# Layer 2's projections: the mLSTM gate rows before the values and output gates, their scans beside those, and the first split of `wo2` in the regular flow

### What is the reference?

```python
p = h @ w_in
mq, mk, mv, mo, mi, mf, dq, dk, dv = split(p)          # 8 matrices, mi and mf only 4 wide
q_m, k_m = split(silu(causal_dwconv([mq, mk])))
ig = mi + gb[:4]                                       # [4 heads, 512]
lf = log_sigmoid(mf + gb[4:])
# mLSTM: needs cumsum(lf), a running maximum of ig - cumsum(lf), and q_m, k_m, mv
hm = rmsnorm(mlstm(q_m, k_m, mv, ig, lf)) * norm_g * sigmoid(mo)
lam = exp(sum(lq1 * lk1)) - exp(sum(lq2 * lk2)) + 0.2
od = rmsnorm(diff_attention(dq, dk, dv, lam)) * 0.8
x = x + g1 * ([hm, od] @ w_out)
x = x + g2 * peer(...)                                 # gathers 16 experts x 8 heads for each token
```

### What does the change do?

The gate panel (14) goes between panels 9 and 10. Its rows get scratch space outside `over2`: `ig` and `lf` in spent rows of `rowb`, `bb` in a free end of `big2`, and one piece of `cols` for both `tmpr` and `MMr`; the row of ones becomes a broadcast column. VectorE's and ScalarE's work on the gate rows is issued ahead of the fence, among the panels 10 to 13, as are the three small steps for `lam` and the scaled norm row `dg8`. The loops over the panels now do the split of `wo2`'s first panel during panel 13, where before it stood behind the fence. The product of `mo` with the norm row keeps its place behind the last eviction, straight ahead of the fence.

```diff
-        ig, lf, bb, MMr, tmpr, onesrow = (over2[0:4, i * 512:(i + 1) * 512] for i in range(6))
+        ig, lf, bb = rowb[0:4, 0:512], rowb[0:4, 512:1024], big2[0:4, 16400:16912]
+        MMr = tmpr = cols[0:4, COFF["reset"][0]:COFF["reset"][0] + 512]
...
-        order += [("w2", i) for i in range(15)] + ...
+        order += [("w2", i) for i in (*range(10), 14, *range(10, 14))] + ...
...
 # TensorE: panel 14 after "mv"
+                if name == "mv":
+                    pv = panel("w2", 14)
+                    for g in range(2):
+                        projT(sb_, pv, g * 128, 128, ("mg", g), "mg", [(0, TX)])
+                    panel_done("w2", 14)
...
 # VectorE
-            for i in range(10, 14):
-                panel("w2", i)
-            (mo * mng, then fence(5))
+            panel("w2", 14)
+            (sums for lam, dg8)
             V.wait_ge(*at["mm", "mg", 1, 0])
             (ig and lf out of PSUM)
+            panel("w2", 10)
+            (lam)
             V.wait_ge(*at["mg_a", 0])
             e.scalar_tensor_tensor(out=lf, in0=lf, scalar=0.0, in1=tmpr, ...)
-            e.memset(onesrow, 1.0).then_inc(*V.mark())
-            e.tensor_tensor_scan(bb, onesrow, lf, 0.0, ALU.mult, ALU.add).then_inc(*V.mark())
+            e.tensor_tensor_scan(bb, ones[0:4, 0:1].to_broadcast([4, 512]), lf, 0.0, ALU.mult, ALU.add).then_inc(*V.mark())
             (ig - bb, running maximum, signs)
-            remainders(unit["wo2", 0])
+            for i in range(11, 14):
+                panel("w2", i)
+            (mo * mng, then fence(5))
             V.wait_ge(*at["ml_c", 0])
             e.tensor_copy(ac, PS[0][:, 0:16]).then_inc(*V.mark("ml_b", "a"))
-            (sums for lam, lam, dg8)
...
 # ScalarE
+            panel("w2", 14)
+            (exp for lam)
+            (abs, exp, ln of the gate rows)
             (panels 10 to 13 with their evictions, then fence(5))
-            rounded(unit["wo2", 0])
-            (abs, exp, ln of the gate rows)
             A.wait_ge(*at["ml_b", "a"])
             e.activation(emc, PS[0][:, 16:32], ACT.Exp).then_inc(*A.mark("ml_b2", "e"))
-            (exp for lam)
```

More of the change, by code:

```diff
@@ L385, in build @@
             order += ([("ada", i)] if i < 24 else []) + [f]
-        order += [("w2", i) for i in range(15)] + [("wo2", i) for i in range(4)] + [("wq", i) for i in range(8)]
+        order += [("w2", i) for i in (*range(10), 14, *range(10, 14))] + [("wo2", i) for i in range(4)] + [("wq", i) for i in range(8)]
         slot_of = {o: n for n, o in enumerate(order)}
@@ L1465, in vector_program @@
                                   ).then_inc(*V.mark("ev_v", *key))
-            for i in range(10, 14):
-                panel("w2", i)
[L1468 to L1471, removed]
+            panel("w2", 14)
+            e.tensor_tensor_reduce(out=lt, in0=row("lq1"), in1=row("lk1"), scale=1.0, scalar=0.0, op0=ALU.mult, op1=ALU.add,
+                                   accum_out=ls[:, 0:1]).then_inc(*V.mark())
+            V.wait_ge(*V.last)
+            e.tensor_tensor_reduce(out=lt, in0=row("lq2"), in1=row("lk2"), scale=1.0, scalar=0.0, op0=ALU.mult, op1=ALU.add,
+                                   accum_out=ls[:, 1:2]).then_inc(*V.mark("lam", 0))
+            e.tensor_scalar(dg8, row("dng"), 0.8, None, ALU.mult).then_inc(*V.mark())
             V.wait_ge(*at["mm", "mg", 1, 0])
@@ L1478, in vector_program @@
                             ).then_inc(*V.mark("mg", "mg", 1, 0))
+            panel("w2", 10)
+            V.wait_ge(*at["lam_e", 0])
+            e.tensor_tensor(ls[:, 2:3], ls[:, 1:2], ls[:, 0:1], ALU.subtract).then_inc(*V.mark())
+            V.wait_ge(*V.last)
+            e.tensor_scalar(ls[:, 2:3], ls[:, 2:3], -0.2, None, ALU.add).then_inc(*V.mark())
             V.wait_ge(*at["mg_a", 0])
             e.scalar_tensor_tensor(out=lf, in0=lf, scalar=0.0, in1=tmpr, op0=ALU.min, op1=ALU.subtract).then_inc(*V.mark())
-            e.memset(onesrow, 1.0).then_inc(*V.mark())
             V.wait_ge(*V.last)
-            e.tensor_tensor_scan(bb, onesrow, lf, 0.0, ALU.mult, ALU.add).then_inc(*V.mark())
+            e.tensor_tensor_scan(bb, ones[0:4, 0:1].to_broadcast([4, 512]), lf, 0.0, ALU.mult, ALU.add).then_inc(*V.mark())
             V.wait_ge(*V.last)
@@ L1492, in vector_program @@
             e.tensor_scalar(MMr, MMr, -1.0, None, ALU.mult).then_inc(*V.mark("mg", "rows"))
-            remainders(unit["wo2", 0])
+            for i in range(11, 14):
+                panel("w2", i)
+            mng = row("mng").rearrange("p (o c) -> p o c", o=1).to_broadcast([128, 4, 512])
+            V.wait_ge(*at["ev_a", "mo", 1, NT - 1])
+            e.tensor_tensor(mo, mo, mng, ALU.mult).then_inc(*V.mark())
+            fence(5)
             V.wait_ge(*at["ml_c", 0])
             e.tensor_copy(ac, PS[0][:, 0:16]).then_inc(*V.mark("ml_b", "a"))
[L1496 to L1505, removed]
             def head_norm(i):
@@ L2071, in scalar_program @@
                 panel("w2", i)
[L2072 to L2076, removed]
-            rounded(unit["wo2", 0])
+            panel("w2", 14)
+            A.wait_ge(*at["lam", 0])
+            e.activation(ls[:, 0:2], ls[:, 0:2], ACT.Exp).then_inc(*A.mark("lam_e", 0))
             A.wait_ge(*at["mg", "mg", 1, 0])
@@ L2085, in scalar_program @@
             e.activation(tmpr, tmpr, ACT.Ln, bias=1.0).then_inc(*A.mark("mg_a", 0))
+            for i, name, dst, fn in ((10, "dv", dv, ACT.Copy), (12, "mo", mo, ACT.Sigmoid)):
+                for g in range(2):
+                    panel("w2", i + g)
+                    evict_rows((name, g), dst, CW * g, fn=fn)
+            fence(5)
             A.wait_ge(*at["ml_b", "a"])
             e.activation(emc, PS[0][:, 16:32], ACT.Exp).then_inc(*A.mark("ml_b2", "e"))
-            A.wait_ge(*at["lam", 0])
-            e.activation(ls[:, 0:2], ls[:, 0:2], ACT.Exp).then_inc(*A.mark("lam_e", 0))
             def head_norm(i):
```

### What did one profiled run look like?

The page is one execution under the profiler, slowest core; times in us unless marked ns, Lnnn a source line. Parts: engine busy times, 40 slices in busy tenths (PEclk is TensorE's granted clock), DMA queues, the critical chain, the costliest instruction groups (busy, mean ns, idle before and its releaser), DMA issues.

```text
span 2525.4 us, 31183 instructions
## 1 busy us (share of the span) xinstructions
PE 2186.3 (87%) x12384; PEld 1605.6 (64%) x12384; DVE 1411.5 (56%) x2860; ACT 630.4 (25%) x1054; POOL 878.5 (35%) x822
## 2 busy tenths in 40 slices
PE   7996778999997996668997996889978999988887
PEld 6885476988987895447776885546767855521111
DVE  3328446677645523675478989788997623410000
ACT  3123332232233313232211110436111134410000
POOL 0005000000000000000016656666656767777774
PEclk8997888999998998779998998989989999999999
DMA  4110013544421221002259999989999999999997
GB/s 170 67 51 1 1 67 145 197 169 176 172 91 61 84 100 50 1 1 84 69 182 358 387 413 353 350 311 376 385 359 408 419 419 418 419 419 419 420 420 322
DMA packets 146481, 587.92 MB, mean 233 GB/s; under 512 B 16272, under 2 KB 16400, under 8 KB 133664
## 3 DMA queue, kind: packets, MB, share of 16 engines
q0 software_dynamic: 110592, 402.70, 40.1%
q1 hardware_dynamic: 34560, 176.70, 18.5%
q10 hardware_dynamic: 1184, 6.53, 0.6%
HBM read 582.19 MB, written 3.67 MB: 232 GB/s over the span
## 4 chain that ended last, share of the span: by engine, by line
DVE 17%; PE 12%; DMA 10%; POOL 7%; issue 5%; ACT 1%; DVEq 0%; POOLq 0%; ACTq 0%
DVE cols L1801 8%; POOL big L2342 5%; DMA big<-vtab,big 5%; PE ps L988 4%; DMA hres<-vtab,big 3%; PE ps L938 2%; DMA big<-utab,cols 2%; POOL hres L2342 1%; PE ps L512 1%; PE ps L925 1%; PE ps L513 1%; PE ps L514 1%; DVE big L1619 1%; DVE big L1625 1%; DVE cols L1621 1%
## 5 line engine op out<-in xcount | busy, mean ns | idle before, releaser
L925 PE MATMUL ps<-rowb,raw 128*128 128x256 f32 x2048 | 463.9, 387 | 32.8 <-DMA raw<-ucols 17.4
L925 PEld LDWEIGHTS ps<-rowb,raw 128*128 128x128 f32 x2048 | 392.0, 194 | 101.8 <-ACT Aj L2172 17.8
L988 PE MATMUL ps<-big,cols 128*32 128x512 f32 x1380 | 370.5, 622 | 34.6 <-DMA big<-vtab,big 27.2
L2342 POOL DMA_INDIRECT big<-vtab,big x345 | 335.3, 972 | 127.2 <-issue 87.3
L2247 POOL TENSOR_TENSOR small<-small,cols 128x1 f32<-128x1 f32 (+3 forms) x33 | 25.4, 769 | 980.8 <-DVE small L1373 402.0
L2342 POOL DMA_INDIRECT big<-utab,cols x144 | 175.1, 1216 | 125.5 <-DVE big L1801 44.1
L988 PEld LDWEIGHTS ps<-big,cols 128*32 128x32 f32 x1380 | 67.3, 110 | 234.1 <-DMA big<-vtab,big 164.3
L1801 DVE CUSTOM_DVE_ANT_0 cols<-big 128x1024 f32<-128x1024 f32 x144 | 176.7, 1227 | 45.2 <-DMA big<-utab,cols 28.7
L2172 ACT ACTIVATE Aj<-ps 128x512 f32<-128x512 f32 x64 | 67.8, 1065 | 405.0 <-PE ps L925 405.0
L512 PE MATMUL ps<-xhb,whb 128*128 128x512 f32 x400 | 161.7, 404 | 5.2 <-DVE xlb L1087 5.1
L513 PE MATMUL ps<-xhb,wlb 128*128 128x512 f32 x400 | 159.0, 398 | 0.0
(11 more groups left out here) (375 smaller groups left out, 4542.2 us busy)
## 6 DMA issues: line engine op xcount, KB each, us to landing
raw<-ucols SPq DMA_DIRECT2D x128, 512.0 KB, 6.8
raw<-ff SPq DMA_DIRECT2D x32, 1024.0 KB, 4.9
raw<-w SPq DMA_DIRECT2D x24, 1024.0 KB, 4.8
raw<-ada SPq DMA_DIRECT2D x24, 1024.0 KB, 4.8
raw<-wo SPq DMA_DIRECT2D x8, 1024.0 KB, 4.8
raw<-wq SPq DMA_DIRECT2D x8, 1024.0 KB, 4.8
big<-vtab,big POOLq DMA_INDIRECT x345, 12.5
out<-hres SPq DMA_DIRECT2D x7, 512.0 KB, 7.4
```

The source lines that it names most:

```text
L925: ins = e.matmul(PS[b][:, c:c + 256], lhsT=un[j % NU][:, k, :], rhs=h2T[k // 4][:, k % 4, :], start=(k == 0), stop=(k == 7))
L988: ins = e.matmul(PS[hf][32 * j:32 * j + 32, :], lhsT=win[:, c0:c0 + 32], rhs=gs[i][:, hf * 512:(hf + 1) * 512], start=(m == 0), stop=(m == ...
L2342: e.indirect_dma_start(gs[i], None, utab if st == "U" else vtab, bass.IndirectOffsetOnAxis(ap=idx, axis=0)).then_inc(sems[f"l_g{i}"], 16)
```

### What were the times without the change?

| what | value |
|---|---|
| time, median of 3 (lowest to highest) | 2527.63 us (2526.95 to 2534.14) |
| profiled execution, time and span | 2527.24 us, 2525.4 us |
| TensorE busy, VectorE busy, ScalarE busy, GpSimd busy | 87%, 56%, 25%, 35% |
| 870.0 to 981.5 us (projection): TensorE busy, granted clock | 111.50 of 111.50 us, 1.00 |
| 981.5 to 996.0 us (gate rows): TensorE busy, granted clock | 1.28 of 14.50 us, 0.67 |
| 996.0 to 1125.0 us (mixers): TensorE busy, granted clock | 86.55 of 129.00 us, 0.69 |
| split of a panel: ScalarE L1840, VectorE L1033 | 1.91 us, 2.29 us |
| VectorE's subtractions for panels 13 and 14 start at | 950.18 and 961.54 us, 11.36 us apart |
| gate rows: out of PSUM on VectorE, log-sigmoid on ScalarE | 981.91 to 983.30 us, 983.77 to 988.27 us |
| the rest of the gate rows on VectorE, two scans in it | 988.30 to 994.23 us |

### What was predicted before the run?

The prediction took matmuls to bound layer 2's projection and the gate rows' chain the stretch before the mixers. Saving 10.8 us (15.3 to 4.5) plus about 1 us of clock, it forecast 2516.0 us, range 2511.5 to 2519.5.

### Faster or slower?

New time over old: 0.9972, so close to no change.

| what | before | after |
|---|---|---|
| median of 16 runs each (lowest to highest) | 2527.60 us (2523.96 to 2536.63) | 2521.87 us (2515.02 to 2526.61) |
| ratio after to before | | 0.9972, 95% interval 0.9961 to 0.9982 |
| profiled execution, time and span | 2527.24 us, 2525.4 us | 2521.78 us, 2520.0 us |
| last projection matmul ends | 981.80 us | 985.28 us |
| handover: from there to the mLSTM's first VectorE step | 17.34 us, to 999.14 | 7.58 us, to 992.86 |

The kernel is faster, by 0.28% in this comparison, which is about 7 us with an interval of 4.5 to 9.9 us. The spans of the two profiles differ by 5.4 us: +3.5 ahead of the handover, -9.8 in it, +1.9 in the mixers, -1.0 behind them. The +3.5 is +4.23 up to the first matmul of layer 2's projection and -0.75 in the projection.

A forecast was written before the change was run, and what follows sets the result against it.

The forecast's parts named there:

- That TensorE would wait 2.9 us for an eviction and the product of the output gates: After layer 2's last projection matmul: 0.42 us to the product's start, product 2.29, handovers about 0.2, 2.9 in all.
- That the first mLSTM matmul would come 1.6 us behind the first transpose, so 4.5 us instead of 15.3 and 10.8 saved: At the handover: transposes 0.98 us, VectorE's copy at once, matmul 0.53 after it; 4.5 us instead of 15.3.
- That a shorter idleness would keep part of the first matmuls at full speed, worth 1 us: At the mLSTM's start: with about 3 us of TensorE idleness, part of the first matmuls at 2.4 GHz, about 1 us.
- That no split would hold TensorE up, with 1 us to spare: In layer 2's projection: panel 11's split done in about 10.3 us against 11.36 per panel; stall none or under 1 us.
- That the mixers and everything behind them would just follow earlier: After the handover: all 15.27 us before the mLSTM's first matmul are on the path, since everything after follows behind.

### Why the forecast had the mechanism and overstated the gain

The main cause of the measured gain: between layer 2's last projection matmul and the mLSTM's first step on VectorE, the handover, the kernel before needed 17.34 us, most of it the gate rows' chain (out of PSUM, log-sigmoid on ScalarE, two scans) with TensorE idle; the changed kernel needs 7.58 and 7.59 us in its two profiles, 9.8 less. With the gate rows moved alone it was 9.69 us, with only the split of `wo2`'s first panel (ScalarE's rounding, VectorE's subtraction) moved 15.86, so the gate rows carry most of it. Measured on the whole time the gain is 0.28% (0.18% to 0.39%) in one comparison and 0.43% (0.27% to 0.59%) in a second one of the same kernel: 7 and 11 us, where 11.6 were forecast.

**That TensorE would wait 2.9 us for an eviction and the product of the output gates:** right. It waited 2.85 us, for a product that took 2.29.

**That the first mLSTM matmul would come 1.6 us behind the first transpose, so 4.5 us instead of 15.3 and 10.8 saved:** this step failed. It came 2.66 us behind it, 5.50 us after the last projection matmul, and 9.8 were saved. The transposes were quicker than taken (0.63 us at the full clock, where 0.98 had been read at half of it), but VectorE's copy behind them was followed by a table load of 1.28 us on ScalarE, ahead of the small Exp that the matmul waits for. In the kernel before, that load ran in the shadow of the scans, at 988.28, and the forecast took its 0.53 us between copy and matmul from there. Moving the Exp and Ln ahead of the Sigmoids left the Sigmoid's table in place at the fence. With one spare Exp ahead of the fence the load ran under the product, and the handover was 5.92 us instead of 7.58: 1.28 less by the load and 0.38 by a quicker first matmul. The Trainium skill, "ScalarE: Activation LUTs", section "What ACT_TABLE_LOAD costs", gives about 1283 ns for the load and about 1380 ns more for a drain. The trace agrees with the first figure, 1.28 us; of the second it shows nothing: the load began 0.10 us behind the copy it waited for, and the Exp 0.02 us behind the load. So the measured 1.3 us counts.

**That a shorter idleness would keep part of the first matmuls at full speed, worth 1 us:** this step failed too. The clock fell at 989.0 us, 3.7 us behind the last projection matmul, and the first mLSTM matmul took 2.04 us as before. It was the idleness: with TensorE's gaps filled by spare matmuls the clock held, and the same work took 1.09 us. The table load has a share in this too: with the load out of the way by the spare Exp, the matmul came ahead of the fall, 4.2 us behind the projection, and took 1.66 us, so 0.4 of the forecast 1 us was there. The Trainium skill, "TensorE: Matmul & The Clock Gate", Part 1, says that the default state is throttled and activity releases it; the rows of both kernels agree: the clock was at 2.4 GHz through the busy projection and fell at 986.4 us before, 4.6 us into TensorE's idleness, and at 989.0 us after, with eight small transposes as its only work in 3.7 us.

**That no split would hold TensorE up, with 1 us to spare:** right, with more to spare. The forecast put the late split's end 10.3 us behind the gate panel (its terms add up to 10.2), and it came after 8.8, 2.6 us ahead of the panel's end. The small Exp for `lam` had loaded Exp's table before, so that ScalarE's log-sigmoid took 3.2 us instead of 4.5.

**That the mixers and everything behind them would just follow earlier:** not quite. The mixers took 138.3 us in one profile of the changed kernel and 136.0 in another, with the same VectorE work. The longer one goes with a lower mean clock of TensorE, 0.68 against 0.71, and over all eight profiles, of six kernels with the same mixers, they run from 136.0 at 0.71 to 141.0 at 0.64. This can give 2 us of the 9.8 back, or nothing. It isn't the new place of the gate rows in memory: with the gate rows moved and the split left, the mixers took 136.4 us, as before.

**The range, 2511.5 to 2519.5 us:** too narrow. The median was 2521.87 us, 5.9 over the 2516.0 forecast. The two profiled executions lie at the medians of their kernels (2527.24 and 2521.78 us), so their stages can be set against the forecast: 1.0 us too little in the handover, where the table load was left out, 1.0 for the bonus of clock, 1.9 in the mixers and 3.5 ahead of the handover, less 1.0 behind the mixers, 6.4 in all. The two failed steps are thus 2.0 of it. The largest part, 3.5, comes from ahead of layer 2's projection, where the instructions of both kernels are the same, and it didn't come again: the changed kernel started the projection's first matmul at 814.9 us in one profile and at 808.8 in the other, and the kernel before at 810.7 and 811.0. The projection itself lasted 170.4 to 171.2 us in all eight profiles, so the new order of its panels costs nothing. Single runs spread over 11 us, and the second sample's median, 2518.55 us, lies inside the range: that the first one came out over it is in part luck. Whether the changed kernel comes to the projection later by a us or so is open: kernels with the new order of panels started it at 808.8 to 814.9 us in five profiles, those with the old at 810.2 to 811.0 in three.

### What carries over to other kernels?

Work of a few partitions that sits behind a fence can cost its whole chain, however small each step is; the way out here was scratch memory that doesn't wait for the fence and a place in the queues where TensorE, the busiest engine, has work. When steps move ahead on ScalarE, follow which function ran last before each wait: a table load that was hidden can come out on the path. A gain read from a chain is sharp in the trace (9.8 us twice) while the whole time scatters by 11 us, so forecast the whole with the scatter's width and judge the mechanism by the stretch.

### What did the runs show of the hardware?

- A table load of 1.28 us can wait with the instruction it stands before: it started 0.10 us behind the copy that its Exp waited for. Where a rounding stood between the fence and the Exp, the load ran right behind the rounding, 2.3 us ahead of that copy, and in the kernel before right behind the Ln, 8.3 us ahead of it. Why they differ was not tried.
- TensorE's clock was at 2.4 GHz through 2.85 us of idleness and eight small transposes, and fell to 1.2 GHz at 989.0 us. With spare matmuls in these gaps it stayed at 2.4 GHz until 993.5 us, inside the mixers' own sparse work.
- Runs of one kernel on one core, with the same data, spread over 11 to 15 us out of 2520.
